# Sublayer with retrieved experts: naming the gathered rows by a transpose and selector products, an earlier block of dots, and two more gather slots

**Profiler page.** One profiled execution on the slowest core, in us unless ns is written; L12 is line 12 of the kernel. 1 busy time (PEld: TensorE's weight loads), 2 busy tenths in 40 slices (PEclk: granted clock), 3 DMA queues, 4 the chain that ended last, 5 costly groups with the idle time before them and its releaser, 6 DMA issues.

```text
span 463.8 us, 5565 instructions; the slowest of 8 cores (459.5 to 463.8 us)
## 1 busy us (share of the span) xinstructions
PE 326.9 (70%) x2292; PEld 185.0 (40%) x2292; DVE 250.6 (54%) x451; ACT 110.1 (24%) x184; POOL 90.8 (20%) x91
## 2 busy tenths in 40 slices
PE   0485999799988997885456706079958855765565
PEld 0463786588767682612122303034425323200010
DVE  4973223496697862202065696999998994000000
ACT  2631213256368942132020202011101110000000
POOL 3200000048400000000005500024413441743000
PEclk9998899989999998677785755755557756956766
DMA  8999999999999999999999999349999999999991
GB/s 194 331 331 331 343 337 343 311 329 343 343 338 338 342 340 338 334 342 341 348 347 326 336 330 345 132 142 312 339 341 335 344 346 338 330 327 331 343 326 69
DMA packets 23040, 146.51 MB, mean 316 GB/s; under 512 B 4226, under 2 KB 4883, under 8 KB 5688
## 3 DMA queue, kind: packets, MB, share of 16 engines
q1 hardware_dynamic: 11996, 83.27, 53.2%
q0 software_dynamic: 9216, 62.25, 39.4%
q10 hardware_dynamic: 1802, 0.63, 0.7%
HBM read 150.72 MB, written 0.28 MB: 326 GB/s over the span
## 4 chain that ended last, share of the span: by engine, by line
DMA 38%; PE 25%; DVE 25%; issue 6%; ACT 2%; SPq 2%; POOL 0%; ACTq 0%; POOLq 0%; DVEq 0%
DMA ring<-in_tiles 27%; DMA slot<-in_peer_v,v_rows_of 12%; DVE slot L1290 9%; PE bank L397 8%; PE bank L666 3%; PE bank L722 3%; PE bank L411 3%; DVE ring_lo L966 2%; PE bank L383 2%; DVE found L1241 1%; PE bank L384 1%; DVE found L1242 1%; PE bank L387 1%; PE bank L700 1%; PE bank L711 1%
## 5 line engine op out<-in xcount | busy, mean ns | idle before, releaser
L700 PE MATMUL bank<-hn_parts,picks 128*128 128x512 f32 x128 | 65.7, 642 | 25.3 <-DVE dots L1290 24.5
L1290 DVE CUSTOM_DVE_ANT_0 slot<-slot,bank 128x1024 f32<-128x1024 f32 x64 | 73.4, 1216 | 1.3 <-PE bank L700 1.2
L722 PE MATMUL bank<-slot,own_weight 128*32 128x512 f32 x256 | 46.5, 831 | 24.3 <-DMA slot<-in_peer_v,v_rows_of 23.0
L1359 POOL DMA_INDIRECT slot<-in_peer_u,rows_of x32 | 32.0, 999 | 155.9 <-DVE rows_of L1222 81.2
L383 PE MATMUL bank<-h_hi,w_hi 128*128 128x256 f32 x128 | 39.4, 308 | 26.3 <-DVE ring_lo L966 26.3
L700 PEld LDWEIGHTS bank<-hn_parts,picks 128*128 128x128 f32 x128 | 29.2, 280 | 60.4 <-DVE dots L1290 58.4
L1363 POOL DMA_INDIRECT slot<-in_peer_v,v_rows_of x32 | 31.8, 994 | 46.3 <-PE bank L722 26.1
L966 DVE TENSOR_TENSOR ring_lo<-ring,w_hi 128x1024 fp32r<-128x1024 f32 x16 | 19.0, 1222 | 40.5 <-ACT w_hi L761 40.5
L383 PEld LDWEIGHTS bank<-h_hi,w_hi 128*128 128x128 f32 x128 | 26.9, 210 | 32.4 <-DVE ring_lo L966 19.1
L384 PE MATMUL bank<-h_lo,w_hi 128*128 128x256 f32 x128 | 38.4, 300 | 0.0
L387 PE MATMUL bank<-h_hi,ring_lo 128*128 128x256 f32 x128 | 38.3, 299 | 0.0
(11 more groups left out here) (276 smaller groups left out, 468.3 us busy)
## 6 DMA issues: line engine op xcount, KB each, us to landing
ring<-in_tiles SPq DMA_DIRECT2D x76, 1024.0 KB, 30.0
xT<-in_xT SPq DMA_DIRECT2D x4, 512.0 KB, 7.4
small<-in_small SPq DMA_DIRECT2D x1, 922.0 KB, 25.3
bias<-bias_rows ACTq DMA_DIRECT2D x4, 128.0 KB, 14.6
slot<-in_peer_u,rows_of POOLq DMA_INDIRECT x32, 16.1
slot<-in_peer_v,v_rows_of POOLq DMA_INDIRECT x32, 22.1
out<-y_rows SPq DMA_DIRECT2D x1, 256.0 KB, 2.2
consts<-in_const SPq DMA_DIRECT2D x1, 193.0 KB, 15.8
```

The lines of the kernel that those rows point to most:

```text
L700: mm = pe.matmul(bank[:, 2 * (k % 3) + s], pick, hn_parts[:, half], start=True, stop=True)
L722: mm = pe.matmul(bank[OWN * j:OWN * (j + 1), 0], own_weight[:, :, i], slot[n % SLOTS][:, 512 * j:512 * (j + 1)], start=(i == 0), stop=(i = ...
L1290: dve.tensor_tensor_reduce(rows, rows, flat[:, 1024 * (k % 3):1024 * (k % 3 + 1)], 1.0, 0.0, ALU.mult, ALU.add, dots[:, half, i:i + 1]).th ...
L1359: pool.indirect_dma_start(slot[n % SLOTS][:], None, peer_u, bass.IndirectOffsetOnAxis(ap=rows_of[:, i:i + 1], axis=0))\
```

**Timings so far.**

| | us |
|---|---|
| median of 3 runs (465.25 to 466.06) | 465.96 |
| the profiled execution | 465.59 |
| its span, slowest core (core 6) | 463.8 |
| spans of the 8 cores | 459.5 to 463.8 |
| TensorE busy, share | 326.9, 70% |
| VectorE busy, share | 250.6, 54% |
| GpSimd busy, share | 90.8, 20% |
| data moved by DMA | 146.51 MB, mean 316 GB/s |

**Reference program.**

```python
def peer(h, w_query, sub_keys, expert_u, expert_v):   # 8 heads, 2 x 128 sub-keys, 16384 experts
    s1, i1 = lax.top_k(s[..., 0, :], PEER_TOPK)        # PEER_TOPK = 16
    s2, i2 = lax.top_k(s[..., 1, :], PEER_TOPK)
    cand = s1[..., :, None] + s2[..., None, :]
    cand_id = i1[..., :, None] * PEER_NKEYS + i2[..., None, :]
    top_s, pos = lax.top_k(cand, PEER_TOPK)
    ids = jnp.take_along_axis(cand_id, pos, axis=-1)
    g = jax.nn.softmax(top_s, axis=-1)
    a = gelu(jnp.einsum('nd,nkd->nk', hx, expert_u[e])) * ge
    return jnp.einsum('nk,nkd->nd', a, expert_v[e])
```

**Patch.** Ids. `name_rows` loses diag. Instead TensorE transposes `picked` itself (both sub-key numbers of all ranks, 32 rows of 128 columns) right after choose(u), ScalarE copies the result to `picksT` in bf16 (whole numbers under 128 are exact in it), and 16 bf16 products with a selector `name_of` (128 for the first number of rank k, 1 for the second) write id_row. So id_row is now ordered by rank, then by pair of head and token, instead of by item, then by partition. `place` is adapted with a few small VectorE operations once, and a home is turned back into item and partition by shifts and masks.

Order. Eight items' dots stand before find_homes(1) instead of one.

Slots. From gather 24 on there are 14 slots. The two new ones lie in the 16 KB of id_row, so gathers 24 and 25 wait for v_rows_ready = 2, which find_homes(1) sets when it has read id_row. Later gathers wait for the reader of the gather 14 before them.

```diff
+SLOTS, MORE_SLOTS = RING, 2
+WIDER_AT = 2 * SLOTS
...
+        if n < WIDER_AT:
+            s = n % SLOTS
+        else:
+            s = (SLOTS + n - WIDER_AT) % (SLOTS + MORE_SLOTS)
...
+            def turn_picks(u):
+
+                pe.wait_ge(picks_ready, u + 1)
+                pe.transpose(bank[0:2 * TOPK, ID_BANK[1], 0:P], picked[:, u, 0:2].rearrange("p a k -> p (a k)"), eye)\
+                  .then_inc(picks_turned, 1)
...
             def spread_ids(u):
-                pe.wait_ge(diag_ready, u + 1)
-                if u == 1:
-                    pe.wait_ge(queryT_out, 2)
-                for k in range(4):
-                    if 4 * u + k >= 2:
-                        pe.wait_ge(id_row_out, 4 * u + k - 1)
-                    pe.matmul(bank[:, ID_BANK[k % 2]], ones, diag[u][:, 4 * k:4 * (k + 1)].rearrange("p m r -> p (m r)"),
-                              start=True, stop=True).then_inc(id_row_spread, 1)
+                pe.wait_ge(picksT_out, u + 1)
+                for b in range(4):
+                    if 4 * u + b >= 2:
+                        pe.wait_ge(id_row_out, 4 * u + b - 1)
+                    for k in range(4 * b, 4 * (b + 1)):
+                        mm = pe.matmul(bank[:, ID_BANK[b % 2], P * (k % 4):P * (k % 4 + 1)],
+                                       name_of[:, k:k + 1].broadcast_to([2 * TOPK, P]), picksT[:, u], start=True, stop=True)
+                    mm.then_inc(id_row_spread, 1)
...
+                    if u == 1 and i == 5:
+                        turn_picks(0)
                     if u == 1 and i == 6:
                         spread_ids(0)
...
                 if i == 0:
+                    turn_picks(1)
                     spread_ids(1)
...
+                act.wait_ge(picks_turned, u + 1)
+                act.copy(picksT[:, u], bank[0:2 * TOPK, ID_BANK[1], 0:P]).then_inc(picksT_out, 1)
...
-                dve.tensor_tensor(diag[u][:], along(eye, HALF, P), over(row_id[:, u], HALF, P), ALU.mult)\
-                   .then_inc(diag_ready, 1)
...
-                dve.tensor_scalar(home_u[:, 1], home_u[:, 0], 7, None, ALU.logical_shift_right)
-                link(dve.tensor_scalar(home_u[:, 2], home_u[:, 0], P - 1, None, ALU.bitwise_and))
-                link(dve.tensor_copy(home_f[:, u], home_u[:, 1:3]))
...
+                at = home_u[:, 0]
+                dve.tensor_scalar(home_u[:, 1], at, 4, 7, ALU.logical_shift_right, ALU.bitwise_and)
+                dve.tensor_scalar(home_u[:, 2], at, 11, None, ALU.logical_shift_right)
+                dve.tensor_scalar(home_u[:, 3], at, 7, TOPK - 1, ALU.logical_shift_right, ALU.bitwise_and)
+                link(dve.tensor_scalar(home_u[:, 4], at, HALF - 1, None, ALU.bitwise_and))
+                link(dve.tensor_copy(home_f[:], home_u[:, 1:5]))
+                link(dve.scalar_tensor_tensor(out=home_at[:, u], in0=home_f[:, 0:2], scalar=float(TOPK), in1=home_f[:, 2:4],
+                                              op0=ALU.mult, op1=ALU.add))
...
                 if u == 1:
-                    take_dots(0, 1)
+                    take_dots(0, HALF // 2)
                 find_homes(u)
-            take_dots(1, HALF)
+            take_dots(HALF // 2, HALF)
...
-                if n >= SLOTS:
-
-                    before, bi = GATHERS[n - SLOTS]
+                elif BEFORE[n] is None:
+
+                    pool.wait_ge(v_rows_ready, UNITS)
+                else:
+                    before, bi = GATHERS[BEFORE[n]]
```

More of the change, by code:

```diff
@@ L86, with _slots @@
 GATHER_AT = {name: n for n, name in enumerate(GATHERS)}
+def _slots():
+    where, before, turn = [], [], []
+    for n in range(2 * ITEMS):
+        if n < WIDER_AT:
+            s = n % SLOTS
+        else:
+            s = (SLOTS + n - WIDER_AT) % (SLOTS + MORE_SLOTS)
+        earlier = [m for m, t in enumerate(where) if t == s]
+        before.append(earlier[-1] if earlier else None)
+        turn.append(len(earlier) + 1)
+        where.append(s)
+    return where, before, turn
+SLOT_OF, BEFORE, TURN = _slots()
 CONST, SMALL = {}, {}
@@ L133, in peer_layer @@
         slot = [sb(f"slot{s}", (last + s) % RING * wide, [P, D]) for s in range(SLOTS)]
+        slot += [sb(f"slot{SLOTS + s}", (RING + 2 + s) * wide, [P, D]) for s in range(MORE_SLOTS)]
         id_row = sb("id_row", (RING + 2) * wide, [P, PICKS])
@@ L221, in peer_layer @@
         acted = sb("acted", H + 8 * K + 384, [P, ITEMS])
-        diag = [sb(f"diag{u}", at, [P, HALF, P]) for u, at in enumerate(((RING + 3) * wide, C))]
+        picksT = sb("picksT", H + 5 * K + 192, [2 * TOPK, UNITS, P], BF16)
+        name_of = sb("name_of", H + 5 * K + 704, [2 * TOPK, TOPK], BF16)
         at_row = [sb(f"at_row{u}", G + 4 * K * u, [P, HALF, P], BF16) for u in range(UNITS)]
@@ L317, in peer_layer @@
         zeroed = sem("zeroed")
-        soft_shifted, soft_exped, ids_ready, weights_ready = (sem(n) for n in (
-            "soft_shifted", "soft_exped", "ids_ready", "weights_ready"))
-        rows_in = [sem(f"rows_in{s}") for s in range(SLOTS)]
+        soft_shifted, soft_exped, ids_ready = (sem(n) for n in ("soft_shifted", "soft_exped", "ids_ready"))
+        rows_in = [sem(f"rows_in{s}") for s in range(SLOTS + MORE_SLOTS)]
         hn_spread, dotted, dot_acted, v_used = (sem(n) for n in ("hn_spread", "dotted", "dot_acted", "v_used"))
@@ L719, in add_experts @@
                 n = GATHER_AT["v", i]
-                pe.wait_ge(rows_in[n % SLOTS], 16 * (n // SLOTS + 1))
+                pe.wait_ge(rows_in[SLOT_OF[n]], 16 * TURN[n])
                 for j in range(QUARTERS):
-                    mm = pe.matmul(bank[OWN * j:OWN * (j + 1), 0], own_weight[:, :, i], slot[n % SLOTS][:, 512 * j:512 * (j + 1)],
+                    mm = pe.matmul(bank[OWN * j:OWN * (j + 1), 0], own_weight[:, :, i], slot[SLOT_OF[n]][:, 512 * j:512 * (j + 1)],
                                    start=(i == 0), stop=(i == ITEMS - 1), skip_group_check=True)
@@ L1179, in _ @@
                    .then_inc(hn_lo, 1)
+            dve.wait_ge(lanes_set, 3)
+            link(dve.tensor_scalar(low_bits[:, 2:3], low_bits[:, 0:1], TOPK - 1, None, ALU.bitwise_and))
+            link(dve.tensor_copy(low_f[:], low_bits[:, 2:3]))
+            link(dve.tensor_scalar(low_f[:], low_f[:], float(P - 1), None, ALU.mult))
+            link(dve.tensor_scalar(place[:], place[:], low_f[:], None, ALU.add))
+            link(dve.scalar_tensor_tensor(out=name_of[:], in0=eye[0:2 * TOPK, 0:TOPK], scalar=float(KEYS),
+                                          in1=eye[0:2 * TOPK, TOPK:2 * TOPK], op0=ALU.mult, op1=ALU.add))
             iota = con("iota").rearrange("p (a m) -> p a m", a=1).broadcast_to([P, TOPK, TOPK])
@@ L1234, in weigh @@
                 dve.tensor_scalar(weights[:, u, 0], twiceT[:, 0], first, None, ALU.mult)
-                dve.tensor_scalar(weights[:, u, 1], twiceT[:, 1], second, None, ALU.mult).then_inc(weights_ready, 1)
+                dve.tensor_scalar(weights[:, u, 1], twiceT[:, 1], second, None, ALU.mult)
             def find_homes(u):
@@ L1288, in take_dots @@
                         dve.wait_ge(hn_spread, k + 1)
-                        rows = slot[n % SLOTS][:, half * 1024:(half + 1) * 1024]
+                        rows = slot[SLOT_OF[n]][:, half * 1024:(half + 1) * 1024]
                         dve.tensor_tensor_reduce(rows, rows, flat[:, 1024 * (k % 3):1024 * (k % 3 + 1)], 1.0, 0.0,
```

49 lines of the change are left out of this document (26 added, 23 removed).

**Outcome.** The kernel now needs 1.5% less time.

| | before | changed |
|---|---|---|
| median, us | 466.01 (465.25 to 466.34, 4 runs) | 458.77 (457.63 to 459.56, 4 runs) |
| ratio | | 0.9845, 95% interval 0.9816 to 0.9874 |
| profiled execution, span of the slowest core | 463.8 (core 6) | 457.7 (core 5) |

The account below looks back on a forecast made before the run. The prediction took the kernel as bound by its 146.5 MB DMA transfer, with one 14.3 us hole. Span 463.8 - 13.6 + 3.5 = 453.7, plus 1.8 and 0.37, gave 455.9 us; 452 to 459.5 at 68%, full range 451.0 to 461.5.

Parts of the forecast that it names:

- The hole and its filling: DMA transfer near 290 to 310: eight items' dots first cut the 14.3 us hole to 0.7, -13.6 us.
- Ids by transpose: Id spread on TensorE: sixteen bf16 products take about 2 us; first search starts 2.9 us sooner, second choice 2.4.
- Rival 1: Hole half stays: id products at fp32 price delay gather 20 by up to 6.3 us, 462.2; 14% for over 459.5.
- Last one ended at about 256.5: ScalarE's four copies of unit 0's ids set the pace; last ends at about 256.5 instead of 259.34.
- Slots: Change from u to v gathers: twelve slots could have cost 0 to 3 us, fourteen cost nothing.
- Skipped rows: End of the v gathers: rank order drops duplicate rows unevenly over DMA engines; +3.5 us, bounds 0 and 6.5.
- Rival 5: V gathers with engines in lockstep: each lasts its full eight rows, 14.3 us lost, 466.6 or more; 4%.
- The sum: Whole kernel: span 463.8 - 13.6 + 3.5 = 453.7 us, giving a time of 455.9.

Follow-up runs that it names:

- e1: Changed kernel with item 0's dots alone ahead of the second search, as in the kernel before: 470.5 us, ratio 0.9953 to the kernel before.
- e8: Changed kernel with the turned picks and the selector kept in fp32: 474.3 us, ratio 1.0050 to the kernel before.
- e2: Kernel before with eight items' dots ahead of the second search and nothing else of the change: 465.6 us, ratio 0.9856 to the kernel before.
- e11: e2 with each gather from the fifth on waiting until the gather four before it has landed: 465.2 us, ratio 0.9839 to the kernel before.
- e4: Changed kernel where GpSimd issues four gathers, then waits until unit 0's id row is copied: 461.8 us, ratio 0.9764 to the kernel before.
- e6: Changed kernel, each gather from the fifth on waiting until the one four before has landed: 460.8 us, ratio 0.9770 to the kernel before.
- e12: Changed kernel with the pacing of e6 in the first twelve gathers only: 460.8 us, ratio 0.9748 to the kernel before.
- e3: Changed kernel with twelve slots instead of fourteen from gather 24 on: 462.8 us, ratio 0.9772 to the kernel before.
- e5: Changed kernel with the id row's ranks laid out 0, 4, 8, 12, 1, 5, ...: 462.5 us, ratio 0.9769 to the kernel before.
- e9: Changed kernel with both the even ranks of e5 and the paced gathers of e6: 459.8 us, ratio 0.9734 to the kernel before.

**Why the prediction was right or wrong.**

The time fell inside the range, but not by the path that was forecast: the cores that set it were late by a wait that the prediction did not have, and other terms were too dear.

**The hole and its filling: right, within 0.5 us on core 6, partly by luck.** Item 0's dots at 278.04 (278.3 forecast), the second search at 296.30 (296.8), gather 20 at 313.11 (313.6), 0.95 us of hole (0.7). Gathers 12 to 19 are 2.3 us apart. e1 gives the proof from the other side. The luck: the first spread began at 251.25, 1.7 us sooner than the 253.0 forecast, and its fourth report came 1.6 us late, so the last copy ended at 255.95. Without the late report it would have been 254.4.

**Ids by transpose: price right.** Eight products in 1.03 us with the last one's drain, 0.107 us from one to the next (0.11 forecast). The third dot waits for nothing, on any core. Rival 1's price is real if the products are fp32: e8 pays 8.0 us, more than its 6.3, because a product took 0.45 us and not 0.36; its two waits, at the first search and the third dot, are both seen (5.7 and 4.5 us). The third dot's wait also shows in e2 and e11, which keep the old spread: once eight items stand first, taking it away is part of what the new ids are worth.

**"Last one ended at about 256.5": the step that failed.** It made ScalarE's copies the pace and had no term for late reports of TensorE. On core 6 it came out at 255.95 by the two errors above, on cores 5 and 7 the last copy ended at 265.3 and 263.0. Each us there moved gather 20 by one, so core 5's came at 322.08 after the end of the backlog near 318. That is the form of rival 1 (the hole half stays, each us delays gather 20), with another cause than the price it named. e4, e6 and e12 take it down to 1.2 us or less by changing when GpSimd issues, and nothing else. The prediction had read one core, the slowest of the kernel before; the sign was in the rows of cores 0 to 3 of that same trace.

**Slots: right that no wait is left, of no weight.** Own weights are out at 382.6 (383.2), the slot comes back at 384.58 (385), share 0.99 from 380 to 400. But twelve slots lose under 1 us by the shares (e3), the low end of the 0 to 3 us.

**Skipped rows: right in kind, the term too large.** +3.5 was taken; the idle of the last 20 us grew by 1.7 us on core 6 and by 2.6 on average (6.2 after 3.6). e5 shows that the order of ranks is a cause of it, and e6 that a deep queue is needed too. That idle time is not yet time: e12 and e9 put its cost at about 1 us or less. By the rule of the Trainium skill ("DMA: Bandwidth & Descriptors", section "The descriptor swizzle") it was 2.7 on core 6, 5.8 on core 0 and 3.9 on average: the trace agrees in sign and in which cores pay more, and measures two thirds of it (2.8 on core 0; cores 0, 1, 3 and 4 pay most by both, 5 and 6 least by the rule and 5, 6 and 7 least in the trace). These counts are estimates from the reference's ids by that rule. Rival 5 (engines in lockstep) did not come.

**The sum.** Core 6 was forecast at 453.7 and took 447.9. Of the 5.8 us, 1.8 are the tail's term (more, if its idle time is not all time). Another 3.7 are the transfer itself: the same 146.56 MB kept the 16 engines busy for 434.6 us before and 430.9 now, summed from the packets; nothing in the change that was looked at explains it; it is 0.5 on core 3 and 2.0 on average of the cores. The slowest core, 457.7, is 4.0 over the forecast. So the time, 2.9 over, is the sum of two misses with opposite signs: a lateness of 9 and 7 us on two cores, and 5.8 us too much on core 6. Without the late cores the slowest would have been core 3 at 451.4, some 453 us of time; without the surplus on the rest, the late ones would have been past 459.5 (453.7 and the 9 us of core 5 make a span of 462.7). That the number came out inside the range is in part luck.

**What to carry to other kernels.**

Read a chain that crosses engines on every core, not only on the slowest: the slack that hides a late step today may be what the change takes away. Here a queue that was fed four transfers ahead was as full as one fed twelve ahead, and issuing at the pace of the transfer left the other engines' handshakes nearly alone. When a change moves work forward, look for the wait that moves with it: with one item first, the second search waited 3.93 us for TensorE's fp32 spread, with eight items first the third dot did, 2.7 to 3.9 us. Where rows are dropped from a gather, look at how the drops fall on partitions, not only at their number.

**What the runs showed of the hardware.**

- While GpSimd issues gathers every 1.2 us, TensorE's completions on the four cores of one die reach the other engines late, by up to 9.3 us (e3, core 7: products ended at 257.7, copy started at 266.99). With four gathers issued and no more, an id report is at most 1.2 us late (e12). It starts after 4 to 9 gathers and outlasts the burst (e3, core 7: last issue of the burst at 264.18, last report at 268.5). ScalarE's reports in the same handshake came at once.
- It is one die in each execution: die 0 in the trace of before, die 1 in that of the changed kernel and on B, die 0 on C. The traces of these cores also hold 50 to 120 fewer semaphore events than the 3,560 or so of the others. Whether both have one cause, which path fills up, and whether the profiler's own records have a part in it, wasn't found.
- In the kernel before and in e2 the ids escaped: there the late reports begin after 5 to 8 gathers, when the last product of the spread is out. With the bf16 products they begin after 4 to 6, in e8 after 6 to 8. Why the new products meet them and the old ones just don't stays open.
- What stands ahead of a queued TensorE step sets that step's time: behind four fp32 products of 128 x 512 (5.46 us on core 0 of e2) the third dot waits 2.7 to 3.9 us (e2, e11), behind sixteen fp32 products of 32 x 128 (0.45 us each) 4.5 us (e8), behind sixteen in bf16 (0.107 us each) not at all.
- Chips differ: the kernel before takes 466.0 us on one and 471.8 to 473.0 on three others.
